# A hybrid encoder block in two phases: the output gate multiplied on VectorE, the GLA norm weight folded on ScalarE, one copy of W_O, and phase 2's q/k in the x buffer

## What was changed

- GpSimd multiplies nothing any more. The 8 products with `gla_norm_g` become ScalarE activations (Identity with a scale per partition), one in each of the steps 4 to 11, after the step's second SiLU; their loads and stores move from GpSimd's to SyncE's DMA queue.
- W_O is copied once and unmultiplied by a converting DMA; the second copy and its reload at the second sequence go. The gate row is broadcast into a tile (`gateB`, in `prodT`'s place), and `residual` on VectorE becomes two operations, PSUM times gate and then plus x.
- q/k of phase 2 lie in the x buffer, which is free after the last norm of phase 1; the load of q/k for step 0 is issued earlier, and x of phase 2 goes to `G` and `gu`. The squares' unused output goes to `tmm` and not to `prodT`.
- VectorE waits for the final norm's weight only where it is first used, and not at the start of phase 2.
- The first load of W_q/W_k is two halves, each with its own semaphore.

```diff
-        xt2 = [xt[0], xt[1], G[0], G[1]]
+        xt2 = [G[0][:], G[1][:], gu[:, 0, :], gu[:, 1, :]]
-        qk2 = flat(gu).bitcast(BF16).rearrange("p (k n) -> p k n", k=4)
+        qk2 = flat(xts).bitcast(BF16).rearrange("p (k n) -> p k n", k=4)
...
@@ def load_qk(e, s)
-                e.wait_ge(d_sg, 2 * NST)
+                e.wait_ge(d_xn, NST)
...
@@ def sp_phase1
+            def fold_load(kc):
+                if kc >= 2:
+                    e.wait_ge(a_fold, kc - 1)
+                e.dma_start(out=fin[kc % 2], in_=w_brg[kc * 128:(kc + 1) * 128, :]).then_inc(ld_f[kc % 2], 16)
+            def fold_store(kc):
+                e.wait_ge(a_fold, kc + 1)
+                e.dma_start(out=wst[W_BG][:, kc * D:(kc + 1) * D], in_=fout[kc % 2]).then_inc(st_f[kc % 2], 16)
...
                     load_h(e, 0)
+                    load_qk(e, 0)
...
                 if s == NST - 1:
-                    load_qk(e, 0)
...
@@ def sp_phase2
+            e.wait_ge(st_pr, 16 * NST)
+            e.dma_start(out=gateB, in_=gates[0:1, :].broadcast_to([128, D])).then_inc(ld_gB, 16)
...
                 if s == PER:
-                    e.wait_ge(r_wo, 2 * PER)
-                    e.dma_start(out=flat(Wqk), in_=wst[W_O + 1]).then_inc(ld_w2[W_O], 16)
+                    e.wait_ge(v_wo, 2 * PER)
+                    e.dma_start(out=gateB, in_=gates[1:2, :].broadcast_to([128, D])).then_inc(ld_gB, 16)
...
@@ def pool_setup
                 if w is Wqk:
                     e.wait_ge(wa_mm, 8)
-                e.dma_start(out=w[:], in_=w_in_v[:, :, c0:c0 + 1024]).then_inc(s, 16)
+                    for n in range(2):
+                        e.dma_start(out=w[:, :, H[n]], in_=w_in_v[:, :, c0 + n * 512:c0 + (n + 1) * 512]
+                                    ).then_inc((s, ld_wk)[n], 16)
...
@@ def pool_phase1
-                e.tensor_tensor(out=fout[k % 2], in0=fin[k % 2], in1=by, op=ALU.mult).then_inc(g_fold, 1)
...
@@ def act_phase1, after the second Silu of step s
+                    if FOLD_S <= s < FOLD_S + 8:
+                        kc = s - FOLD_S
+                        e.wait_ge(ld_f[kc % 2], 16 * (kc // 2 + 1))
+                        if kc >= 2:
+                            e.wait_ge(st_f[kc % 2], 16 * (kc // 2))
+                        e.activation(out=fout[kc % 2], in_=fin[kc % 2], func=AF.Identity, scale=gngT[:, kc:kc + 1]
+                                     ).then_inc(a_fold, 1)
...
@@ def dve_phase2, residual
-                e.tensor_tensor(out=xt2[r][:], in0=P[(c, d)[k]][:, :], in1=xt2[r][:], op=ALU.add).then_inc(v_wo, 1)
+                e.wait_ge(ld_gB, 16 * (j // PER + 1))
+                e.wait_ge(v_mrg, 2 * j + k + 1)
+                e.tensor_tensor(out=tmm[k][:], in0=P[(c, d)[k]][:, :], in1=gateB, op=ALU.mult).then_inc(v_wo, 1)
+                e.wait_ge(v_wo, 2 * j + k + 1)
+                e.tensor_tensor(out=xt2[r], in0=tmm[k][:], in1=xt2[r], op=ALU.add).then_inc(v_xr, 1)
...
-            e.wait_ge(ld_fg, 16)
             for s in range(NST + 1):
...
                     e.wait_ge(b_rx, j + 1)
+                    if j == 0:
+                        e.wait_ge(ld_fg, 16)
```

## The program it belongs to

```python
h = rmsnorm(x, norm_g) * (1 + scale) + shift          # shift, scale, gate = silu(c) @ w_ada + b_ada, per sequence
q, k, v, z_gla, ra_f, ra_b, u, vs, z_gmlp, m_gla, m_gmlp = split(h @ w_in)
o = gla_forward(q, k, v, ra_f) + gla_backward_strict(q, k, v, ra_b)      # 4 heads, chunks of 64
o = o * rsqrt(mean(o * o) + EPS) * gla_norm_g
y_gla  = (o * silu(z_gla)) @ w_br_gla
vs = layernorm(gelu(vs)) * ln_g + ln_b
y_gmlp = (gelu(u) * (gmlp_ws @ vs + gmlp_bs) * silu(z_gmlp)) @ w_br_gmlp  # chunks of 128 tokens
merged = sigmoid(m_gla) * y_gla + sigmoid(m_gmlp) * y_gmlp
y = x + gate * (merged @ w_out)
return rmsnorm(y, final_g)
```

## Baseline

| | |
|---|---|
| time, median of 3 runs | 1662.76 us (1659.22 to 1664.39) |
| the profiled execution | 1659.43 us; span of its slowest core 1657.9 us (cores 1643.7 to 1657.9) |
| busy, share of the span | TensorE 90%, VectorE 57%, ScalarE 49%, GpSimd 6% |
| chain that ended last | TensorE 69%, VectorE 14%, DMA 7%, issue 4%, ScalarE 4% |

### One profiled run, no edit

How to read it: one execution, slowest core, us unless ns; L and a number is a source line. 1 busy time by engine, 2 the same in 40 slices (tenths; PEclk the granted TensorE clock), 3 DMA queues, 4 the chain that set the end, 5 groups by cost and what they waited for, 6 DMA issues and landing times.

```text
span 1657.9 us, 29823 instructions; the slowest of 8 cores (1643.7 to 1657.9 us)
## 1 busy us (share of the span) xinstructions
PE 1490.8 (90%) x11492; PEld 1082.4 (65%) x11492; DVE 937.8 (57%) x1345; ACT 811.6 (49%) x1197; POOL 100.5 (6%) x97
## 2 busy tenths in 40 slices
PE   5759859998988889899957999999999999999997
PEld 0336527666656666677746777777777778777775
DVE  1235818888888888788842445444334543444443
ACT  1325516665655565666633454444545444455542
POOL 1000000121122222000000000000000000000000
PEclk9879979999999999999988999999999999999999
DMA  9993845863343443222693233222235332323311
GB/s 268 186 157 77 193 121 107 190 216 133 145 159 128 141 158 116 86 109 94 219 306 124 90 128 128 102 104 91 82 128 178 128 123 82 110 86 111 122 51 52
DMA packets 64429, 220.74 MB, mean 133 GB/s; under 512 B 10070, under 2 KB 10070, under 8 KB 58270
## 3 DMA queue, kind: packets, MB, share of 16 engines
q1 hardware_dynamic: 45856, 179.52, 30.5%
q0 software_dynamic: 18432, 39.30, 12.7%
HBM read 165.28 MB, written 81.27 MB: 149 GB/s over the span
## 4 chain that ended last, share of the span: by engine, by line
PE 69%; DVE 14%; DMA 7%; issue 4%; ACT 4%; another core or an unknown queue 1%; DVEq 0%; SPq 0%; ACTq 0%; POOL 0%; POOLq 0%
PE ps L660 27%; PE ps L653 13%; PE ps L530 12%; PE ps L523 9%; DMA W<-w_ada 3%; DMA W<-w_in 2%; DVE hT L1118 2%; DVE Cf L1080 1%; DVE tmm L1257 1%; DVE xn L1107 1%; DVE Cb L1080 1%; PE ps L552 1%; DVE T L1233 1%; DVE vsn L1188 1%
## 5 line engine op out<-in xcount | busy, mean ns | idle before, releaser
L530 PE MATMUL ps<-hT,W 128*128 128x256 bf16 x3072 | 363.8, 280 | 20.6 <-DMA W<-w_in 17.6
L530 PEld LDWEIGHTS ps<-hT,W 128*128 128x128 bf16 x3072 | 306.8, 100 | 71.2 <-issue 22.2
L523 PE MATMUL ps<-W,hT 128*128 128x512 bf16 x1024 | 239.6, 388 | 24.4 <-DVE T L1066 11.0
L660 PE MATMUL ps<-hT,W 128*128 128x256 bf16 x2048 | 231.4, 273 | 2.2 <-DVE wsT L1249 2.2
L660 PEld LDWEIGHTS ps<-hT,W 128*128 128x128 bf16 x2048 | 199.6, 98 | 28.7 <-issue 2.6
L523 PEld LDWEIGHTS ps<-W,hT 128*128 128x128 bf16 x1024 | 99.5, 100 | 144.6 <-issue 43.3
L1288 DVE SCALAR_TENSOR_TENSOR qk<-qk,ps 128x1024 f32<-128x1024 f32 x32 | 39.1, 1221 | 266.1 <-PE ps L660 266.1
L844 ACT ACTIVATE vb<-ps 128x1024 bf16<-128x1024 f32 x32 | 32.7, 1023 | 189.5 <-PE ps L523 189.4
L653 PE MATMUL ps<-W,vb 128*128 128x512 bf16 x512 | 117.0, 382 | 6.0 <-DVE T L1233 3.1
L653 PE MATMUL ps<-W,hT 128*128 128x512 bf16 x512 | 115.7, 379 | 3.1 <-DVE tmm L1257 3.1
L660 PE MATMUL ps<-Cf,W 128*128 128x256 bf16 x1024 | 117.0, 273 | 0.0
(11 more groups left out here) (164 smaller groups left out, 2291.5 us busy)
## 6 DMA issues: line engine op xcount, KB each, us to landing
xt<-x SPq DMA_DIRECT2D x48, 512.0 KB, 6.9
s_qk<-qk SPq DMA_DIRECT2D x16, 1024.0 KB, 4.3
gu<-s_qk SPq DMA_DIRECT2D x16, 1024.0 KB, 4.9
W<-s_wst SPq DMA_DIRECT2D x7, 2048.0 KB, 9.9
W<-w_in POOLq DMA_DIRECT2D x5, 2048.0 KB, 52.9
W<-w_ada SPq DMA_DIRECT2D x8, 1024.0 KB, 16.9
s_hts<-hT SPq DMA_DIRECT2D x16, 512.0 KB, 2.8
s_v<-vb SPq DMA_DIRECT2D x16, 512.0 KB, 2.6
```

Of the source, the lines that this page charges most:

```text
L523: ins = e.matmul(P[pr][:, H[n]], lhsT=h[:, kc, k * 128:(k + 1) * 128], rhs=W[:, kc, H[n]], start=(kc == 0), stop=(kc == 7))
L530: ins = e.matmul(P[pr][:, m * ST:(m + 1) * ST], lhsT=W[:, kc, c0 + m * 128:c0 + (m + 1) * 128], rhs=h[:, kc, :], start=(kc == 0), stop=(kc ...
L660: ins = e.matmul(P[pr][:, m * ST:(m + 1) * ST], lhsT=W[:, kc, c0 + m * 128:c0 + (m + 1) * 128], rhs=h[:, kc, :], start=(kc == 0), stop=(kc ...
```

## On the chip

Faster: a run takes 2.6% less time than it did.

The kernel takes 1618.39 us (median of 4 runs, 1616.87 to 1623.4) against 1662.12 us before (median of 4 runs): a ratio of 0.9743, with a 95% interval of 0.9717 to 0.9769, or 43.7 us less. The profiled execution took 1618.64 us; its slowest core has a span of 1617.1 us.

A forecast was written before the change was run, and what follows sets the result against it. TensorE was taken to bound phase 2 and phase 1's undisturbed steps. The terms, -52 - 15 - 5 + 18 = -54 us from about 1662 us, gave 1608 us, range 1592 to 1630 us.

The forecast's parts named there:

- GpSimd's arithmetic: Phase 1, steps 3 to 12: GpSimd's products, not the transfers, slow VectorE, which fills TensorE's operands; steps take 46.7 us each.
- The forecast of 52 us for nine steps: Phase 1, steps 3 to 12: without the products, 9 x 40.84 = 368 us instead of 420.62 us, about 52 us gained.
- The folds on ScalarE: Phase 1: eight ScalarE folds, roughly a microsecond each, should hide behind the matmuls that follow the second SiLU.
- The change of phase: Between phases: earlier q/k load and moved norm-weight wait remove nearly all of TensorE's 9.89 and 6.17 us waits, 15 us.
- The first half of W_q/W_k: First weight load: the first half should land some 5 us earlier, out of the 5.70 us waited for it.
- 17 and 1.4 forecast: Phase 2: TensorE loses about 1.1 us in each of 15 steps, 17 us, and 1.4 us more at the end.
- the 0.3 us to spare: Phase 2: the first gated output is ready 0.3 us ahead of the matmul that waits for it.
- its hand-over: Phase 2: another add of about 1.2 us, with a hand-over of 0.2, comes before the first gated output.

## Review

### Why the prediction came out as it did

**The main cause is GpSimd's arithmetic, as forecast.** The 24 multiplications of weights on GpSimd, in steps 4 to 11 of phase 1, held up VectorE, and VectorE held up TensorE. With the multiplications left out of the old kernel and all its transfers kept, the kernel took 1619.65 us against 1663.33 us, and a step of phase 1 went from 46.16 to 41.11 us (medians of the cores). With 24 multiplications of the same shape alone put on GpSimd in the new kernel, it took 1648.66 us against 1618.39 us, and the step 44.13 against 40.93 us. The forecast of 52 us for nine steps was taken from the slowest core; there it was 52.35 us, and by the medians of the cores 47 us.

How the delay arises can be read in the old kernel's timeline of one step (start, length, engine, line, operation):

```profile
454.58 2.85 POOL L453 TENSOR_TENSOR W<-W 128x1024 bf16<-128x1024 f32 x1 [33.38 <-PE ps L530]
455.45 2.01 DVE L1085 COPY totf<-Cf 128x16 f32<-128x16 f32 x1 [0.17 <-DVE Cf L1080]
457.56 0.69 DVE L1089 TENSOR_TENSOR Cf<-Cf,totf 128x512 f32<-128x512 f32 x1
...
458.17 1.22 DVE L1066 TENSOR_TENSOR T<-ps,T 128x1024 f32<-128x1024 f32 x1
...
459.13 2.35 POOL L453 TENSOR_TENSOR W<-W 128x1024 bf16<-128x1024 f32 x1
459.50 3.11 DVE L1053 TENSOR_SCALAR T<-T,egb 128x256 f32<-128x256 f32 x4
...
462.54 3.80 DVE L1107 TENSOR_SCALAR xn<-xt,ss 128x1024 bf16<-128x1024 f32 x2
...
463.41 2.36 POOL L453 TENSOR_TENSOR W<-W 128x1024 bf16<-128x1024 f32 x1
```

and in the new kernel's, where nothing runs on GpSimd:

```profile
480.48 0.17 DVE L1083 COPY totf<-Cf 128x16 f32<-128x16 f32 x1 [0.17 <-DVE Cf L1078]
...
482.70 1.38 DVE L1051 TENSOR_SCALAR T<-T,egb 128x256 f32<-128x256 f32 x4
483.99 1.41 DVE L1105 TENSOR_SCALAR xn<-xt,ss 128x1024 bf16<-128x1024 f32 x2
```

A copy of 16 columns lasts 2.01 us and ends at 457.46 us, just behind the product that ends at 457.43 us. The three operations are 1.84, 1.73 and 2.39 us longer, together 5.96 us, and the slow step is 46.7 - 40.8 = 5.9 us longer on that core. The add of T, which reads PSUM and one SBUF tile, keeps its 1.22 us, also in the new kernel with the multiplications put back, where it lies wholly under them.

The Trainium skill, "SBUF — State Buffer", section "Who interferes with whom", says that copies and scalings of VectorE in a two-port mode share a port pair with GpSimd, that whoever starts first has it for the whole instruction, and that the other blocks. The trace agrees for the copy: it began 0.87 us behind the product, and 0.17 us became 2.01 us, up to the product's end. One scaling, to xn at 463.20 us, was held up although its record begins 0.21 us ahead of the product's. That a port is what they share is the skill's statement; the runs show who holds up whom.

**The clock was part of it.** Before, the granted clock of these nine steps was 0.96 of full, some stretches having been granted the lower of the two levels (1.2 GHz, not 2.4), with TensorE idle for up to 4.9 us at a time while it waited for hT. After, these waits are at most 1.0 us and the clock is 1.00. One such wait in the old kernel's slow step, with the 32 matmuls behind it and 32 at full clock (timeline of TensorE), and a stretch within those 32 (columns as in the stretches of phase 1, PEclk the third figure from the right):

```profile
476.26 1.01 PE L552 MATMUL ps<-wsT,vsn 128*128 128x128 bf16 x8 [4.79 <-DVE hT L1118]
477.06 4.81 PE L530 MATMUL ps<-hT,W 128*128 128x256 bf16 x32
...
485.61 3.66 PE L530 MATMUL ps<-hT,W 128*128 128x256 bf16 x32
```

```profile
477.00:478.00 1.00, 1.00 (x8) 0.73 (x6) 1.00 (x2) 0.56 (x1) 0.00 (x0) 0.50 1.00 406
```

The same 2878 matmul records were busy 374.64 us before and 361.01 us after, so by an estimate 13.6 of the 52.35 us are matmuls at the lower level. The forecast had this inside its step times without naming it.

**The folds on ScalarE are hidden, as forecast.** Eight of them take 1149 ns each, and the nine steps that hold them last 368.27 / 9 = 40.92 us each, a step without 40.82 us.

**The change of phase gave 9.1 us and not 15.** The forecast added up the two waits that the change removes, for q/k (9.89 us) and for VectorE's copy (6.17 us). Both went. But the next limit was close: the forward state of the first step of phase 2 is written over a tile whose last store to DRAM must have landed, and that 256 KB store was issued behind two weight loads of 2 MB each in the same queue and took 12.9 us. In the new kernel's timeline:

```profile
791.89 0.32 SPq L332 DMA_DIRECT2D W<-s_wst  x1
...
793.55 0.49 SPq L332 DMA_DIRECT2D W<-s_wst  x1
...
803.30 0.32 SPq L312 DMA_DIRECT2D s_sb<-Sb  x1
...
816.29 1.06 ACT L940 ACTIVATE Sb<-T 128x1024 bf16<-128x1024 f32 x1 [6.25 <-DMA s_sb<-Sb]
...
817.49 0.37 PE L682 MATMUL ps<-vb,al4b 128*128 128x256 bf16 x1 [8.65 <-ACT Sb L940]
```

With the two loads issued behind the store, the store landed in 2.4 us, TensorE's wait fell from 8.7 to 2.3 us and the change of phase was 5.5 us shorter (96.3 against 101.8 us, medians of the cores). That is 15.6 us below the old kernel's 111.9 us: the forecast 15 us are there once the store is out of the way. The old kernel issued the same store behind the same loads, but later: with its wait for q/k 19.9 us lie between the second load and the store, where the new kernel has 9.75 us, and the store landed in 3.0 us. In the old kernel's timeline:

```profile
846.67 0.43 SPq L324 DMA_DIRECT2D W<-s_wst  x1
...
866.58 0.32 SPq L313 DMA_DIRECT2D s_sb<-Sb  x1
```

The step that failed is the sum: two waits in a row on the path were added up, without a look at what the earlier issue would put behind the weight loads.

The Trainium skill, "DMA: Bandwidth & Descriptors", section "Queues, rings and completion order", says that each DMA engine takes the descriptors of one queue in their order. The trace agrees: the store took 12.9 us right behind the 4 MB and 2.4 us ahead of them.

**The first half of W_q/W_k gave nothing that the time shows, and not 5 us.** The forecast took a wait of 5.70 us from the slowest core's profile. Of the old kernel's eight cores two wait for this load at all, the other for 1.02 us. With the load in one piece the new kernel took 1619.5 to 1619.8 us, in halves 1617.7 to 1619.6 us. On the slowest cores the same projection of step 3 begins at 291.65 us before and at 291.71 us after. One core's row stood for a wait that differs from core to core. Behind it, in step 2, every core of the old kernel waits 15 to 23 us for the gate's columns of `w_ada`, which can take up an earlier start; no run tests that. The start scatters too much to find a microsecond: by the medians of the cores step 3 begins at 254.6 to 261.9 us in the five profiles with halves and at 258.2 to 264.0 us in the three with one piece.

**Phase 2 paid 19.2 us for its 15 steps and 1.7 us at the end, against 17 and 1.4 forecast.** The mechanism is the one forecast: the first gated output had 0.3 us to spare, and the add of x came in front of it. In the new kernel, columns as in the other timelines:

```profile
1019.73 1.22 DVE L1240 TENSOR_TENSOR tmm<-ps,prodT 128x1024 f32<-128x1024 f32 x1
1021.06 1.23 DVE L1242 TENSOR_TENSOR gu<-tmm,gu 128x1024 f32<-128x1024 f32 x1
...
1022.20 1.65 DVE L1251 SCALAR_TENSOR_TENSOR wsT<-ps,sso,BB 128x256 bf16<-128x256 f32 x4
...
1024.00 7.15 PE L654 MATMUL ps<-hT,W 128*128 128x256 bf16 x64 [1.13 <-DVE wsT L1251]
```

TensorE waits 1.13 us in each step, and the step is 49.42 against 48.13 us, 1.29 us longer where 1.1 was forecast. The add took the 1.2 us forecast, and its hand-over 0.1 and not 0.2 us. But the 0.3 us to spare was not all to spare: also where TensorE waits for it, the matmul begins 0.15 us behind the gated output (1023.85 to 1024.00). And the add of the first tile pushes the second multiplication back by 0.14 us (it begins 3.93 and not 3.79 us behind the start of the matmuls that it reads). With both adds put behind the first gated output, and nothing taken out, the step was 48.13 us on all eight cores, and the kernel took 0.9636 of the old kernel's time instead of 0.9743. So it is the order on VectorE and not its work: in a stretch as long as a step of that kernel it is busy for 23.90 of 48.13 us.

Altogether the forecast sum was -54 us, the slowest cores' profiles differ by 40.8 us and the medians by 43.7 us. Of the 13 us between -54 and -40.8, 5 are the start, 6 the change of phase and 3 phase 2 with its end (20.9 against 18), less 0.6 in phase 1. The slowest core is another one before and after, and the start of one core moves by up to 13.6 us between two profiles of the same kernel, so the split of the start is the least certain.

### What to carry to other kernels

Work on an idle engine is not free when it shares something with an engine on the path: look for a short operation that takes ten times its usual time, and see whose instruction it ends with. When two waits in a row are removed, ask what the next one is, above all a store that must land and stands behind large loads in its queue. When operations are added to an engine with half its time free, put them behind the result that the bound engine waits for next, and check a wait on every core before its length goes into a sum.

### What the runs showed of the hardware that was not expected

- What GpSimd's products cost depends on how they are spaced: 24 of them, three in a row, cost 3.2 us a step; with their stores and loads between them 5.05 us (medians of the cores), since each of three VectorE operations then met a product (in the steps read; the mean scaling to xn took 1173 ns there and 743 ns under three in a row, where none met one).
- A scaling was stretched although its record begins ahead of the product's. Of the pair to xn at 462.54 us the first took its usual 0.74 us; the second began at 463.20 us, 0.21 us ahead of the product, which ended at 465.77 us, and lasted to 466.34 us, 3.14 us in all. So the recorded starts alone do not tell who is held up; whether its access began later than its record is not shown.

```profile
463.20 3.14 DVE L1107 TENSOR_SCALAR xn<-xt,ss 128x1024 bf16<-128x1024 f32 x1
```

- Batch-norm statistics, with one SBUF input, kept their time (679 ns with the products, 684 ns without), also the ones that lay wholly under a product.
- Removing GpSimd's 24 products gave VectorE back more than the 32 new operations of phase 2 (about 1.2 us each) cost it: busy 937.8 us before and 934.5 us after.
